# A two-branch decoder layer: low weight halves of the second branch's projection formed by an accumulating DMA

### What is the reference?

```python
z = hn @ w_in                                   # seven blocks of 2048 columns
xa, sa, vb, gb, sb, ma, mb = split(z)
ya = rg_lru(causal_conv(xa)) * silu(sa);  pa = ya @ w_proj_a
yb = silu(layer_norm(causal_conv(vb * sigmoid(gb)))) * silu(sb)
pb = yb @ w_proj_b                              # the change acts here
merged = sigmoid(ma) * pa + sigmoid(mb) * pb
out = rms_norm(h + merged @ w_out)
```

### Which lines change?

In the 32 chunks by `w_proj_b`, ScalarE makes a second pass over the chunk and writes its negation into `w_lo`, and GpSimd then issues a DMA from `raw` to `w_lo` that adds. The intended value is `raw` less the high half. A second ScalarE copy, with scale -1 and into a float32r tile, stands in for the negated high half. VectorE's `cut_lo` is left out of this stage. The semaphore `lo_summed` takes the place of `lo_ready` for TensorE and for the next load. GpSimd's loads for `merge` are placed between its accumulating DMAs.

```diff
+        SUMMED = 2 * BODY
+        LO_O = B_O * BODY - SUMMED
 # SyncE
-            with sp.Fori(0, CT // 8) as q:
-                body(q + B_B, [c for s in range(4) for c in columns(w_pb_v, plus(q * 1024, 256 * s))])
...
+            for m in range(SUMMED):
+                if m < RING:
+                    sp.wait_ge(lo_ready, B_B * BODY + m + 1 - RING)
+                else:
+                    sp.wait_ge(lo_summed[m % RING], 16 * (m // RING))
+                sp.dma_start(raw_v[:, m % RING], w_pb_v[:, 4 * (m % 4):4 * (m % 4) + 4, 256 * (m // 4):256 * (m // 4 + 1)])\
+                    .then_inc(raw_loaded[m % RING], 16)
...
 # GpSimd
+            def sum_lo(m):
+                pool.wait_ge(negated, m + 1)
+                pool.dma_start(w_lo[:, m % RING, :].bitcast(F32), raw[:, m % RING, :], accum_op=ALU.add)\
+                    .then_inc(lo_summed[m % RING], 16)
+            for m in range(2):
+                sum_lo(m)
...
             pool.wait_ge(yb_ready, CT)
-            for s in range(4):
+            for s in range(2):
                 load_a(0, s)
-            with pool.Fori(1, CT // 8) as q:
-                for s in range(4):
-                    load_a(q, s)
+            for m in range(2, SUMMED):
+                sum_lo(m)
+                if m % 4 == 2 and 4 < m < SUMMED - 2:
+                    load_a(0, (m + 2) // 4)
 # TensorE, multiply
                 passes(w_hi_v, (0, 1))
-                pe.wait_ge(lo_ready, plus(n, 1))
+                if summed:
+                    m = n - B_B * BODY
+                    pe.wait_ge(lo_summed[m % RING], 16 * (m // RING + 1))
+                else:
+                    pe.wait_ge(lo_ready, plus(n, 1))
                 passes(w_lo_v, (0,)).then_inc(multiplied, 1)
 # ScalarE
+            def negate(p):
+                act.activation(w_lo[:, p % RING, :], raw[:, p % RING, :], ACT.Copy, scale=-1.0).then_inc(negated, 1)
             for p in range(2, BODY):
                 cut_hi(B_B, p)
+                negate(p)
             for p in range(BODY):
                 cut_hi(B_B + 1, p)
+                negate(p)
 # VectorE
             for q in range(CT // 8):
                 for p in range(BODY):
-                    cut_lo(B_B + q, p)
                     if p % 4 == 1 and (q, p) != (0, 1):
                         n = 4 * q + p // 4 - 1
                         merge(n // 4, n % 4)
```

More of the change, by code:

```diff
@@ L188, in hybrid_trunk @@
         hi_ready, lo_ready, multiplied = sem("hi_ready"), sem("lo_ready"), sem("multiplied")
+        negated, lo_summed = sem("negated"), [sem(f"lo_summed{s}") for s in range(RING)]
         xa_copied, conv_a_done, c_hi_ready, c_lo_ready = (
@@ L263, in _ @@
                                for c in columns(w_in_v, plus(q * 512, col + 256 * s))])
-            with sp.Fori(0, CT // 8) as q:
-                body(q + B_B, [c for s in range(4) for c in columns(w_pb_v, plus(q * 1024, 256 * s))])
-            for q in range(2):
-                body(B_O + q, [w_out_v[:, 2 * g:2 * g + 2, n * 512:(n + 1) * 512]
-                               for n, g in OUT_STREAM[q * BODY:(q + 1) * BODY]])
+            for m in range(SUMMED):
[5 more added lines that the diff above has]
+                    .then_inc(raw_loaded[m % RING], 16)
+            for m, (n, g) in enumerate(OUT_STREAM):
+                if m < RING:
+                    sp.wait_ge(lo_summed[m % RING], 16 * (SUMMED // RING))
+                else:
+                    sp.wait_ge(lo_ready, LO_O + m + 1 - RING)
+                sp.dma_start(raw[:, m % RING, :].rearrange("p (k n) -> p k n", k=2),
+                             w_out_v[:, 2 * g:2 * g + 2, n * 512:(n + 1) * 512]).then_inc(raw_loaded[m % RING], 16)
             for t in range(TT):
@@ L353, in _, with multiply @@
         def _(pe):
-            def multiply(b, p, tiles, group, raw_x=False):
+            def multiply(b, p, tiles, group, raw_x=False, summed=False):
                 n = plus(b * BODY, p)
@@ L492, in _ @@
                             pe.wait_ge(yb_ready, 4 * g + 4)
-                        multiply(B_B + q, 4 * s + g, y_tokens((2 * s, 2 * s + 1)), g)
+                        multiply(B_B + q, 4 * s + g, y_tokens((2 * s, 2 * s + 1)), g, summed=True)
             for n in range(LAST):
@@ L502, in _ @@
                     hi, lo = (w[:, g % RING, :].rearrange("p (k n) -> p k n", k=2) for w in (w_hi, w_lo))
-                    for ready, weights, parts in ((hi_ready, hi, (x_hi, x_lo)), (lo_ready, lo, (x_hi,))):
-                        pe.wait_ge(ready, B_O * BODY + OUT_STREAM.index((n, g)) + 1)
+                    for ready, base, weights, parts in ((hi_ready, B_O * BODY, hi, (x_hi, x_lo)),
+                                                        (lo_ready, LO_O, lo, (x_hi,))):
+                        pe.wait_ge(ready, base + OUT_STREAM.index((n, g)) + 1)
                         for t in range(TT):
@@ L517, in _ @@
             pe.wait_ge(hi_ready, B_O * BODY + len(OUT_STREAM))
-            pe.wait_ge(lo_ready, B_O * BODY + len(OUT_STREAM))
+            pe.wait_ge(lo_ready, LO_O + len(OUT_STREAM))
             for t in range(TT):
```

### What does the profiler show before the change?

One profiled execution on the slowest core, in us unless ns is written; L12 is line 12 of the kernel. 1 busy time (PEld: TensorE's weight loads), 2 busy tenths in 40 slices (PEclk: granted clock), 3 DMA queues, 4 the chain that ended last, 5 costly groups with the idle time before them and its releaser, 6 DMA issues.

```text
span 1854.9 us, 26126 instructions
## 1 busy us (share of the span) xinstructions
PE 1835.9 (99%) x10220; PEld 1606.7 (87%) x10220; DVE 1085.7 (59%) x1446; ACT 556.3 (30%) x716; POOL 82.7 (4%) x82
## 2 busy tenths in 40 slices
PE   8999999999999999999999999999999999999998
PEld 7899999999999999988888888888888888888886
DVE  7978787879797979786224243434334433433441
ACT  6542333232423242422213223222222221212322
POOL 5500000000000000000000000000000000000000
PEclk9999999999999999999999999999999999999999
DMA  5233323233323323233633333233332333336422
GB/s 187 80 97 92 99 89 107 90 97 96 101 91 94 104 85 102 90 102 115 210 106 114 102 112 103 91 102 91 95 98 90 101 125 124 114 114 210 145 88 91
DMA packets 169445, 201.55 MB, mean 109 GB/s; under 512 B 6192, under 2 KB 153776, under 8 KB 168752
## 3 DMA queue, kind: packets, MB, share of 16 engines
q1 hardware_dynamic: 163360, 176.68, 30.0%
q0 software_dynamic: 6032, 24.12, 3.9%
HBM read 188.19 MB, written 12.58 MB: 108 GB/s over the span
## 4 chain that ended last, share of the span: by engine, by line
PE 95%; DVE 3%; ACT 1%; issue 0%; DMA 0%; SPq 0%; DVEq 0%; ACTq 0%
PE psum L369 84%; PE psum L508 7%; PE psum L522 2%; PE psum L398 1%; DVE x_lo L874 1%; DVE w_lo L784 1%; DVE region L1103 0%; DMA raw<-in_w_in 0%; DVE region L843 0%; ACT w_hi L537 0%; DVE total L882 0%; DVE region L839 0%; ACT wide L568 0%; DVE x_lo L1097 0%; ACT region L773 0%
## 5 line engine op out<-in xcount | busy, mean ns | idle before, releaser
L369 PE MATMUL psum<-x_hi,w_hi 128*128 128x264 f32 (+1 forms) x2560 | 717.1, 329 | 5.0 <-issue 2.8
L369 PE MATMUL psum<-x_lo,w_hi 128*128 128x264 f32 (+1 forms) x2560 | 715.8, 328 | 0.0
L784 DVE TENSOR_TENSOR w_lo<-raw,w_hi 128x1024 fp32r<-128x1024 f32 x288 | 357.0, 1241 | 559.2 <-ACT w_hi L537 557.1
L537 ACT ACTIVATE w_hi<-raw 128x1024 fp32r<-128x1024 f32 x288 | 305.3, 1060 | 1110.0 <-PE psum L369 1030.6
L369 PEld LDWEIGHTS psum<-x_hi,w_hi 128*128 128x128 f32 x2560 | 432.0, 189 | 50.5 <-issue 4.0
L369 PEld LDWEIGHTS psum<-x_lo,w_hi 128*128 128x128 f32 x2560 | 431.6, 188 | 43.9 <-issue 0.5
L369 PE MATMUL psum<-x_hi,w_lo 128*128 128x264 f32 (+1 forms) x2560 | 458.4, 327 | 2.8 <-DVE w_lo L784 2.8
L369 PEld LDWEIGHTS psum<-x_hi,w_lo 128*128 128x128 f32 x2560 | 386.4, 188 | 47.0 <-DVE w_lo L784 3.4
L818 DVE SCALAR_TENSOR_TENSOR region<-region,conv_cols 128x512 f32<-128x512 f32 x480 | 326.6, 745 | 0.0
L369 PE MATMUL psum<-y_hi,w_hi 128*128 128x512 f32 x512 | 199.8, 390 | 0.0
L369 PE MATMUL psum<-y_lo,w_hi 128*128 128x512 f32 x512 | 199.3, 389 | 0.0
(11 more groups left out here) (150 smaller groups left out, 1000.7 us busy)
## 6 DMA issues: line engine op xcount, KB each, us to landing
raw<-in_w_in SPq DMA_DIRECT2D x224, 512.0 KB, 3.5
raw<-in_w_proj_a SPq DMA_DIRECT2D x32, 512.0 KB, 3.4
raw<-in_w_proj_b SPq DMA_DIRECT2D x32, 512.0 KB, 3.4
raw<-in_w_out SPq DMA_DIRECT2D x32, 512.0 KB, 3.8
region<-in_x_channels SPq DMA_DIRECT2D x8, 512.0 KB, 7.5
conv_b_spill<-region POOLq DMA_DIRECT2D x8, 512.0 KB, 3.2
gated_a_spill<-wide POOLq DMA_DIRECT2D x8, 512.0 KB, 3.5
region<-conv_b_spill POOLq DMA_DIRECT2D x4, 1024.0 KB, 10.8
```

Source lines behind the costliest of these rows:

```text
L369: last = pe.matmul(psum[:, bank, 0:width], weights[:, p % RING, k, m * P:(m + 1) * P], operand[part][:, 4 * group + k, t0:t0 + width], sta ...
L537: act.activation(w_hi[:, p % RING, :], raw[:, p % RING, :], ACT.Copy).then_inc(hi_ready, 1)
L784: dve.tensor_tensor(w_lo[:, p % RING, :], raw[:, p % RING, :], w_hi[:, p % RING, :].bitcast(F32), ALU.subtract).then_inc(lo_ready, 1)
```

### How fast was the old version?

| Item | Value |
|---|---|
| time, median of two runs | 1856.67 us |
| span of the profiled execution | 1854.9 us |
| TensorE (PE) busy | 1835.9 us, 99% |
| VectorE (DVE) busy | 1085.7 us, 59% |
| ScalarE (ACT) busy | 556.3 us, 30% |
| GpSimd (POOL) busy | 82.7 us, 4% |
| chain of waits | PE 95%, DVE 3%, ACT 1% |
| hardware-issued DMA queue | 176.68 MB, 30.0% of 16 engines |
| software-issued DMA queue | 24.12 MB, 3.9% of 16 engines |

### Faster or slower?

Run time went up by 1.8%.

| Item | Before | After |
|---|---|---|
| time, median | 1856.67 us | 1890.38 us (1888.36 to 1892.41, 2 runs) |
| ratio of the times, 95% interval | | 1.0181 (1.0152 to 1.0211) |
| span of the profiled execution | 1854.9 us | 1886.6 us |
| TensorE (PE) busy | 1835.9 us | 1844.7 us |
| VectorE (DVE) busy | 1085.7 us | 1047.8 us |

The kernel is slower by 33.7 us. With two runs the interval goes from 1.5% to 2.1%, so it is slower beyond the noise, and whether by more than 2% is not settled. VectorE gave up 38 us of work, and the kernel gained nothing from that.

The account below looks back on a forecast made before the run. TensorE was taken to bound the stage, with the slot's circle deciding: some 12.1 us a turn against 10.88, 0.6 us more per chunk, about 20 us over 32 chunks, gave 1876 us, range 1855 to 1935 us.

Parts of the forecast that it names:

- removing VectorE's pass gives nothing: 32 chunks by `w_proj_b`: taking 39 us of subtractions from VectorE, busy 69.29 of 176 us, gives back nothing; TensorE never waits for it.
- ScalarE has room for the second pass: Same stage: a second ScalarE pass of about 1.06 us fits, as ScalarE waits 4.38 us of every 5.44 us chunk.
- the slot's circle decides: Ring slot: load 3.4, passes 1.06 and 1.06 us, then the sum, must fit 10.88 us; the sum may take about 5.
- The size, 20 us predicted: Ring slot: with a 6.2 us sum a turn takes some 12.1 us, 0.6 us more per chunk, about 20 us in all.
- an addition costs a second read: Accumulating DMA: reading its destination too adds some 1.6 us to a 4.0 us copy, about 5.6 us, 6 to 7 overlapped.
- The rival of a much slower addition: Adding at a third of plain rate or slower: sum near 9 us, some 64 us more, 1921 us; no separate chance.

### Why was the prediction right in its mechanism and short in its size?

**The cause.** The time rose by 33.7 us because the reload of a weight slot had to wait until an accumulating DMA had read it. Load, high half, negation and sum then ran one after another in a ring of two slots, 12.96 us a turn on average, while TensorE uses up two chunks in 10.88 us. The slowing of loads and sums by each other has its part inside that circle: with the shortest of each, 3.3 and 4.5 us, and 2.3 us between them a turn would be 10.1 us by an estimate, and fit. Opening that circle with a third slot for the raw weights, with every DMA and pass kept, brought the time to 1865.04 us, 25 of the 34 us back. Shortening it by 1.3 us, with the negation on VectorE beside the first pass, gave 1866.86 us. With a plain copy in place of the sum, which took 3.2 us and left the loads at 3.4 us, the circle fitted and the time was 1855.79 us, as before the change. Accumulating DMAs put beside the old kernel, with no reload waiting for them, left it at 1856.38 us.

**That removing VectorE's pass gives nothing: right.** VectorE's busy time fell from 1085.7 to 1047.8 us, and no run became faster than the kernel before. TensorE was 100% busy in the stage, so nothing was to be had there.

**That ScalarE has room for the second pass: right.** In the run with the plain copy the pass was there and TensorE had no idle time in 165 us. The pass still matters as a link of the circle: GpSimd issues the sum 2.30 us after the high half starts.

**That the slot's circle decides, with room for about 5 us of sum: right.** The circle was what the runs moved. The prediction's threshold was a load of 3.4 us, two passes and a sum of about 5 us. The sum took 5.2 us by the median and 5.6 us on average, so with loads of 3.4 us the circle would have been too long by some 0.5 us only; the slower loads did the rest.

**The size, 20 us predicted and 34 measured: the load was the term that was mis-sized.** A turn was forecast at 12.1 us: load 3.4, two passes and hand-overs 2.5, sum 6.2. Over 28 turns of the stage it measured 13.1 us on average: load 4.9, a wait of ScalarE for TensorE 0.2, two passes and hand-overs 2.4, sum 5.6. The hand-overs were right, and the sum was put too high by 0.6 us. The load was put too low by 1.5: the prediction let the sum be slowed where it meets the other slot's load, and left the load at the 3.4 us of the kernel before. In the run with a plain copy the loads had a median of 3.4 us again, so it is the addition that slowed them. The 1.0 us a turn is 0.5 us for a chunk, some 15 us over 32 chunks, against a miss of 14. That the sum was put too high hid part of the error in the load.

**A part that the prediction did not name: what a wait leaves behind it.** TensorE's idle time in the stage is 22.9 us; 8.8 us more is its own work made longer. About 5 us of that are 18 restarts at 0.3 us each, and 3.4 us are the clock, which fell in two places. Over 6 us with a wait of 1.81 us in them the granted clock averaged 0.80, and behind the wait matmuls started 0.43 us apart in place of 0.23, the 1.2 GHz level in place of 2.4. These microseconds lie within the measured turn and are not to be added to the miss. The Trainium skill, "TensorE: Matmul & The Clock Gate", section "HAM oscillation — how this bites in real kernels", describes a clock that falls in every wait of 3 to 5 us for a DMA. TensorE's idle times here were shorter, at most 2.36 us, and the clock fell behind two of 17, those of 1.81 and 2.36 us. What set these two apart was not tested: it did not fall behind one of 2.10 us.

**That an addition costs a second read, some 1.6 us more than a copy: right in kind, low in size.** The sum took 2.0 us more to land than a plain copy between the same places (5.2 against 3.2 us). The software queue took 1.94 times the engine time per byte, with some plain loads in it. The prediction reached nearly the right sum from a copy that was too slow, the 4.0 us of a load from memory. The Trainium skill, "Collectives: The Full Stack", section "The bandwidth ceiling: the fold count and why AG ≠ RS ≠ AR", says of a reduce-scatter that it moves data at about half the rate of a gather since the add needs two source reads, with a measured ratio of 1.93. The 1.94 here is of a like size. It is that of a whole queue, so the price of the addition alone lies somewhat above it, and the runs do not show the reads one by one.

**The rival of a much slower addition did not come about.** It had the addition at a third of the plain rate and the sum near 9 us; the rate was about half, and the longest sum took 8.5 us.

**What stays open.** With three slots 8.8 us remained. In that kernel's trace 6.1 us are TensorE's idle time until sums that landed late; 2.3 us of idle time in the first 300 us have no cause shown. Leaving out GpSimd's other loads there changed nothing (1865.37 us), so they are not the cause. Each sum that left TensorE idle had a load of raw weights issued within 1.0 us of it, which suggests that the two slow each other, but no run moved the loads away from the sums; contention of the transfers alone, on the old order of waits, cost nothing (1856.38 us at a DMA share of 0.88). In the two-slot kernel leaving out the same loads of GpSimd gave 1883.74 us, 6.6 us less, with intervals that overlap.

### What carries over to other kernels?

Before a pass is moved from an idle engine to a DMA, write down the circle of the buffer that it reads: everything from one reload to the next, at the times that the transfers take when they overlap, against what the bottleneck engine takes for as many chunks as there are slots. Here 4.9 + 2.3 + 5.6 us and a wait of 0.2 stood against 10.88 us, where the times without overlap would have fitted, and the freed engine had been off the critical path from the start. Where the circle is too long, a slot more for the one buffer that is held (25 us) or two steps side by side (23.5 us) was worth far more here than six loads fewer beside it (about 6.6 us). A cheaper transfer in the circle, the plain copy, took the whole loss away.

### What did the runs show of the hardware?

- TensorE's clock fell behind a wait of 1.81 us in one place and not behind ones of 1.85 and 2.10 us in others; only 3.4 us of the 34 are due to it.
- An accumulating DMA of 512 KB within SBUF took 5.2 us to land (4.5 to 8.5), a plain one between the same places 3.2 us (2.8 to 5.3). Issuing it kept GpSimd busy for 0.85 us against 0.55. Loads of 512 KB from memory took 4.6 us beside the first kind and 3.4 us beside the second.
- Transfers can be slowed a lot at no cost: with 32 sums beside the old kernel the weight loads went from 3.4 to 5.5 us and the time stayed at 1856.38 us, since two slots that are released by a 1.2 us subtraction leave that room.
- Negating 128 x 1024 elements into float32r took VectorE 0.70 us and ScalarE 1.04 us, and between the end of that pass and GpSimd's DMA instruction lay 0.3 us in either case.
